# A hybrid Mamba-2 and Conformer layer on eight cores: the Conformer convolution as banded matrices over token phases, and the scan's decay taken by ScalarE out of PSUM

## The chip, the cores and the metric

One Trainium2 chip; the same program runs on its 8 cores (core pair 2b, 2b+1 holds prompt b, each core half of its tokens, and each core also holds 16 of the 128 sample sequences). The time of a run is that of the slowest core in device microseconds. Each core has a matrix engine (TensorE, PE in the rows; its weight loads are PEld), VectorE (DVE), ScalarE (ACT), GpSimd (POOL) and SyncE (SP), which here only issues DMAs.

## The reference, cut to what matters

One layer: RMSNorm, one input projection whose columns feed two branches, one output projection, a residual, then a gated MLP with a short convolution. The two branches:

```
xbc = silu(causal_dwconv(xbc, width 4));  dt = softplus(dt + dt_bias)
cs  = cumsum(dt * A) within a chunk
L[i, j] = exp(cs[i] - cs[j]) for j <= i, else 0          # per head
y = (C B^T * L) (x dt) + (C h_prev) exp(cs);  h = h * exp(cs[-1]) + B^T (x dt exp(cs[-1] - cs))
...
u = cf_a * sigmoid(cf_g)                                  # 2048 channels
u = causal_dwconv(u, width 31, 30 older rows given)       # per channel
u = silu(layernorm(u over channels))
out = concat(rmsnorm(y * silu(z)), u) @ w_out
```

## The kernel before, in words

Channels lie on the 128 partitions and tokens along the free dimension: a core computes 1024 prompt tokens (plus a halo) and 64 sample tokens, 1120 columns in all (`TM`). Weights are streamed as blocks of 128 output channels by GpSimd's queue, with a cast to bf16, into `NSL` = 5 slots (`ask`; one block may be loaded when the block `NSL` earlier has been used). Each engine's program is written out by hand (`program_pe`, `program_act`, `program_dve`, `program_pool`, `program_sp`); engines run their lists in order and meet by counters (`Count`).

The stages, in order:

- Norm of the prefix (the 1024 tokens ahead of the core's own), then 20 strips of projection for the prefix (`prefix_strip`, 32 matmuls of 512 columns each; PORDER), each followed on VectorE by four taps of the short convolution (`taps`). From the ninth strip on, two prefix chunks per strip are turned (`prefix_state`: five transposes, line 393 and 394), scaled by VectorE (line 999 and 1000) and summed into the prefix's state (`prefix_sum`, line 405). PE stands in order: strip, turn, sum of the chunk before, turn, sum; the two turns use one PSUM bank, 6.
- 24 strips of projection for the core's own tokens (`x_strip`, XORDER), with the last eight prefix chunks behind the first two.
- The Conformer stage: for each of 16 channel strips k, the gate g and the value a in three pieces each (`conf_gemm`, 16 matmuls of 373 columns a piece; ScalarE makes the sigmoid, VectorE the product u, `conf_u`), and the convolution v (`conf_conv`): 31 matmuls with a diagonal matrix for one tap each, for three tiles of 342 columns, and 31 of 64 columns for the samples. GpSimd builds the 31 diagonals (`build_diag`, 128 x 3968). Between these pieces stand the items of the scan, dealt out evenly by `conformer_order` (160 groups over 144 pieces): A (turn a chunk, spread cs over heads: `chunk_A`), E (the decay), B (outputs and state: `chunk_B`), q (an old sample state: `old_state`), h (GpSimd prepares such a state: `prepare`, line 1276 to 1282).
- The scan's decay: TensorE spreads cs[i] over partitions into two PSUM banks, VectorE subtracts cs[j] per head and takes the minimum with 0 (line 1081, 8 instructions a chunk), ScalarE takes one exp over all 8 heads (line 819), VectorE multiplies with the masked C B^T (line 1089).
- SyncE loads and stores the sample states (`load_state`, line 1376 and 1400) in the order of the q items. Ahead of the first loads stands one copy from DRAM to DRAM of the older convolution rows, `o_cfold`, 2048 rows by 16 samples of 26 values each.
- The z gate and LayerNorm (`z_stage`), the output projection (`out_stage`), the MLP.

## Time and profile before

| | |
|---|---|
| Runs shown | 3021.59, 3026.03 and 3389.02 us, median 3026.03 |
| Profiled execution | 3021.43 us; span of its slowest core 3020.3 us |
| PE / PEld / DVE / ACT / POOL busy | 82% / 50% / 46% / 22% / 15% of the span |
| Chain that ended last | PE 77%, DVE 9% |
| Spans of the 8 cores | 3000.6 to 3020.3 us, mean granted clock 0.90 |

Busy shares are of the whole span, over stages with different limits. The granted clock (PEclk) is a share of full speed: 1.00 is 2.4 GHz, 0.50 is 1.2 GHz, a value between them is a mix of the two over the stretch. The 1.1 us between the span and the execution's time lie outside the instructions. The run of 3389.02 us is no measure of this program's work and is not used.

### The profile page before, as it was taken

How to read it: one execution, taken by the hardware profiler on the slowest of the kernel's cores; microseconds unless marked ns; L12 is line 12 of the kernel's file. 1: busy time of each engine (PE TensorE's matmuls, PEld its weight loads, DVE VectorE, ACT ScalarE, POOL GpSimd, SP SyncE). 2: the span in 40 equal slices, each digit the busy share in tenths (PEclk: the TensorE clock that was granted, in tenths of full speed). 3: DMA queues.
4: the chain of work that ended last, by engine and by line, in shares of the span. 5: the costliest groups of instructions: out<-in, count | busy, mean ns of one | idle time of the engine just before them, and what ended most of it. 6: DMA issues, size and time to landing. Idle time of an engine off the chain costs nothing.

```text
span 3020.3 us, 43857 instructions; the slowest of 8 cores (3000.6 to 3020.3 us)
## 1 busy us (share of the span) xinstructions
PE 2485.4 (82%) x16252; PEld 1507.4 (50%) x16252; DVE 1385.5 (46%) x2330; ACT 666.5 (22%) x1429; POOL 449.7 (15%) x529
## 2 busy tenths in 40 slices
PE   3856669920679788887888899999999999999995
PEld 1322346610445455554554456646656665666663
DVE  3653336620355555556524521156642555245523
ACT  3431123310112121212126500022210222022211
POOL 0000000000444434434310000000000000000000
PEclk9977769955789889998899899989999999999997
DMA  7421115499432323233222454434444444444433
GB/s 205 112 47 28 28 23 89 76 32 22 80 81 62 85 68 81 62 71 78 75 40 43 88 129 70 70 61 75 76 69 73 76 75 67 71 81 75 71 62 130
DMA packets 132175, 219.45 MB, mean 73 GB/s; under 512 B 74016, under 2 KB 76448, under 8 KB 130592
## 3 DMA queue, kind: packets, MB, share of 16 engines
q0 software_dynamic: 37552, 133.64, 26.6%
q1 hardware_dynamic: 94416, 83.01, 15.5%
q8 instruction: 134, 2.20, 0.3%
q14 instruction: 73, 0.60, 0.1%
HBM read 320.60 MB, written 33.04 MB: 117 GB/s over the span
## 4 chain that ended last, share of the span: by engine, by line
PE 77%; DVE 9%; another core or an unknown queue 5%; issue 4%; ACT 3%; POOL 1%; DMA 1%; DVEq 0%; ACTq 0%; POOLq 0%; SPq 0%
PE pb L351 23%; PE pb L595 22%; PE pb L609 11%; PE pb L516 7%; PE pb L580 4%; PE pb L576 4%; DVE arena L962 2%; DVE arena L955 1%; PE pb L491 1%; DVE arena L1081 1%; DVE arena L1196 1%; DVE arena L1251 1%; PE pb L520 1%; DMA arena<-wdt 1%
## 5 line engine op out<-in xcount | busy, mean ns | idle before, releaser
L351 PE MATMUL pb<-arena 128*128 128x364 bf16 (+5 forms) x4096 | 788.2, 356 | 3.8 <-ACT arena L831 3.7
L595 PE MATMUL pb<-arena 128*128 128x363 bf16 (+1 forms) x4128 | 653.7, 320 | 4.6 <-DVE arena L1210 2.4
L351 PEld LDWEIGHTS pb<-arena 128*128 128x128 bf16 x4096 | 423.8, 105 | 347.3 <-issue 114.7
L595 PEld LDWEIGHTS pb<-arena 128*128 128x128 bf16 x4128 | 404.4, 98 | 253.5 <-issue 22.7
L962 DVE SCALAR_TENSOR_TENSOR arena<-arena 128x1120 f32<-128x1120 bf16 (+2 forms) x304 | 416.4, 1370 | 31.7
L609 PE MATMUL pb<-arena 128*128 128x363 bf16 (+1 forms) x2064 | 327.1, 321 | 12.9 <-DVE arena L1238 11.8
L959 DVE TENSOR_SCALAR arena<-arena 128x1120 f32<-128x1120 bf16 (+2 forms) x130 | 111.5, 857 | 392.1 <-ACT arena L878 230.5
L609 PEld LDWEIGHTS pb<-arena 128*128 128x128 bf16 x2064 | 203.7, 99 | 133.7 <-issue 18.1
L516 PE MATMUL pb<-arena 128*128 128x342 bf16 x1488 | 228.9, 312 | 6.5 <-POOL arena L1294 6.3
L488 PE MATMUL pb<-arena 128*128 128x4 bf16 x256 | 15.5, 165 | 228.1 <-POOL arena L1282 162.2
L871 ACT CAST arena<-pb 128x364 bf16<-128x364 f32 (+1 forms) x172 | 79.8, 464 | 518.4 <-PE pb L595 518.4
L1244 DVE TENSOR_TENSOR arena<-pb,arena 128x363 f32<-128x363 f32 x144 | 77.1, 536 | 249.9 <-PE pb L609 249.9
L516 PEld LDWEIGHTS pb<-arena 128*128 128x128 bf16 x1488 | 143.4, 98 | 84.5 <-issue 11.8
L1263 POOL DMA_DIRECT2D arena<-w_in x92 | 51.0, 557 | 860.9 <-PE pb L351 679.5
L1263 POOL DMA_DIRECT2D arena<-w_up x86 | 45.6, 530 | 601.4 <-PE pb L595 511.2
L580 PE MATMUL pb<-arena 128*128 128x363 bf16 (+1 forms) x768 | 130.5, 318 | 4.5 <-DVE arena L1196 4.4
L488 PEld LDWEIGHTS pb<-arena 128*128 128x128 bf16 x256 | 13.6, 98 | 240.9 <-issue 237.9
L576 PE MATMUL pb<-arena 128*128 128x363 bf16 (+1 forms) x768 | 130.5, 325 | 0.1
L1294 POOL TENSOR_TENSOR arena<-arena 128x3968 bf16<-128x3968 bf16 x16 | 109.2, 6824 | 89.9 <-PE pb L520 88.8
L1202 DVE TENSOR_TENSOR arena<-pb,arena 128x363 f32<-128x363 f32 (+1 forms) x48 | 25.5, 536 | 204.8 <-PE pb L580 204.8
L852 ACT ACTIVATE arena<-arena 128x1090 bf16<-128x1090 f32 x32 | 35.6, 1112 | 334.9 <-DVE arena L1202 236.2
L1115 DVE COPY arena<-pb 128x16 f32<-128x16 f32 x64 | 10.7, 167 | 210.6 <-PE pb L488 210.6
(183 smaller groups left out, 2328.9 us busy)
## 6 DMA issues: line engine op xcount, KB each, us to landing
arena<-w_in POOLq DMA_DIRECT2D x92, 512.0 KB, 5.2
arena<-w_up POOLq DMA_DIRECT2D x86, 512.0 KB, 5.3
arena<-st_ssm SPq DMA_DIRECT2D x64, 256.0 KB, 2.8
o_sssm<-arena SPq DMA_DIRECT2D x64, 256.0 KB, 2.1
arena<-w_out POOLq DMA_DIRECT2D x32, 512.0 KB, 6.4
arena<-w_down POOLq DMA_DIRECT2D x32, 448.0 KB, 4.8
arena<-xmt SPq DMA_DIRECT2D x5, 1792.0 KB, 8.3
arena<-xres SPq DMA_DIRECT2D x16, 545.0 KB, 16.0
```

Source lines behind the costliest of these rows:

```text
L351: m = e.matmul(pb[b][:, 0:n], lhsT=w, rhs=x, start=(j == 0), stop=(j == len(pieces) - 1))
L516: m = e.matmul(pb[b][:, 0:n], lhsT=diag[:, i, :], rhs=pr[:, c0 + i:c0 + i + n], start=(i == 0), stop=(i == 30))
L576: e.matmul(pb[b][:, 0:n], lhsT=wa[:, j, :], rhs=cfm[:, j, c0:c0 + n], start=(j == 0), stop=False)
L580: m = e.matmul(pb[b][:, 0:n], lhsT=wb[:, j, :], rhs=xc[:, j, c0:c0 + n], start=False, stop=(j == 15))
L595: m = e.matmul(pb[b][:, 0:n], lhsT=wv[:, j, :], rhs=h2T[:, j, c0:c0 + n], start=(j == 0), stop=(j == 15))
L609: m = e.matmul(pb[b][:, 0:n], lhsT=wv[:, j, :], rhs=gv[:, j, c0:c0 + n], start=(j == 0), stop=(j == s1 - s0 - 1))
L871: e.copy(out=fpre[j][:, c0:c0 + w], in_=pb[b][:, 0:w]).then_inc(ACT.sem, ACT.up((key, "pre", t)))
L959: e.tensor_scalar(out=a[:, 0:ncol], in0=pr[:, 0:ncol], scalar1=w[0], scalar2=w[ntap], op0=ALU.mult, op1=ALU.add).then_inc(DVE.sem, DVE.up())
L962: e.scalar_tensor_tensor(out=a[:, 0:ncol], in0=pr[:, i:i + ncol], scalar=w[i], in1=a[:, 0:ncol], op0=ALU.mult, op1=ALU.add).then_inc(DVE.s ...
L1244: e.tensor_tensor(out=x1[:, k, 2 + c0:2 + c0 + n], in0=pb[BK["d", p, k, t]][:, 0:n], in1=x1[:, k, 2 + c0:2 + c0 + n], op=ALU.add).then_inc ...
L1263: e.dma_start(out=wsl[i % NSL][:, 0:nk * 128], in_=W[name][idx]).then_inc(WL[i % NSL].sem, WL[i % NSL].up(None, 16))
L1294: e.tensor_tensor(out=diag, in0=ident.unsqueeze(1).to_broadcast([128, 31, 128]), in1=pcf[:, k, 0:31].unsqueeze(2).to_broadcast([128, 31, 1 ...
```

## The change

Five things change together.

- **Convolution.** Tokens are split by their position modulo 8 (the phase). `conf_u` writes u by phase into `ub` (8 phases x 213 columns); SyncE stores `ub` to DRAM (`scr_u`), waits for that, and loads it back in 8 DMAs such that 128 partitions hold 16 channels x 8 phases. There the 31 taps are 5 shifts of a banded 128 x 128 matrix: 8 channel groups x 5 matmuls of 209 columns replace 93 of 342 and 31 of 64. GpSimd builds the bands in two halves (`build_band`, 128 x 2560 each, from taps that SyncE loads for each strip). ScalarE adds the bias into `ob` (16 instructions a strip instead of 3), which goes through DRAM (`scr_v`) and 8 more DMAs back to channels on partitions. The convolution of strip k stands in two halves inside strip k + 1, after its third and its sixth piece; `conformer_order` now deals 160 groups over 128 pieces.
- **Decay.** TensorE first adds -1e30 for later tokens to each of the two banks (one matmul of 456 columns), then cs[i]; ScalarE takes the exp out of PSUM per head with -cs[j] as its bias (8 instructions a chunk). VectorE's 8 subtractions are gone.
- **Prefix states.** Two turns stand ahead of a strip and the two sums behind it, in banks 6 and 5; they begin one strip later, and the last ten stand at the first five strips of the core's own tokens. XORDER changes with it.
- **`o_cfold`.** It is copied whole (rows of 480 values, one run each) and after the Conformer stage; the host takes the part it needs.
- **Memory.** `NSL` is 4. GpSimd asks for the two blocks of a strip at once. The LayerNorm and the z stage read phases (an extra small piece for the samples), the tiles of z and of the projections after it are 344, 344 and 402 columns instead of 364, 363 and 363; several tensors move to other places.

```diff
-CT = [(0, 374), (374, 373), (747, 373)]
-YT = [(0, 364), (364, 363), (727, 363)]
+CT = [(0, 376), (376, 376), (752, 368)]
+YT = [(0, 344), (344, 344), (688, 402)]
-NSL = 5
+NSL = 4
...
+            tl.insert(5, ("v", k - 1, 1))
+            tl.insert(3, ("v", k - 1, 0))
...
+            if i >= 9:
+                out += [("turn", *divmod(2 * (i - 9) + c, 8)) for c in range(2)]
             out.append(("strip", s, i))
+            if i >= 9:
+                out += [("sum", *divmod(2 * (i - 9) + c, 8)) for c in range(2)]
-            if i >= 8:
-                out += [("state", (i - 8) // 4, 2 * ((i - 8) % 4) + c) for c in range(2)]
...
-            for i in range(31):
-                m = e.matmul(pb[b][:, 0:n], lhsT=diag[:, i, :], rhs=pr[:, c0 + i:c0 + i + n], start=(i == 0), stop=(i == 30))
+                    for q in range(5):
+                        o = ((2 * pair + j) * 5 + q) * 128
+                        m = e.matmul(pb[b][:, j * 209:(j + 1) * 209], lhsT=band[:, o:o + 128], rhs=vb[:, g, q:q + 209], start=(q == 0), stop=(q == 4))
...
-                claim(4 + half, (DVE, ("seg", g, c, half)))
+                claim(4 + half, (ACT, ("E", g, c, half)))
+                later = far[0:r, 0:r] if c < 9 else far_s[0:r, 0:r]
+                e.matmul(pb[4 + half][0:r, 0:4 * r].rearrange("p (a b) -> p a b", a=4), lhsT=ident[0:r, 0:r], rhs=later.unsqueeze(1).to_broadcast([r, 4, r]), start=True, stop=False)
...
-                e.activation(out=seg[0:r, 0:8 * r], in_=seg[0:r, 0:8 * r], func=AF.Exp).then_inc(ACT.sem, ACT.up(("E", a, b)))
+                        e.activation(out=seg[0:r, h * r:(h + 1) * r], in_=pb[4 + half][0:r, q * r:(q + 1) * r], func=AF.Exp,
+                                     bias=ncs[0:r, b, 8 * a + h:8 * a + h + 1], scale=1.0).then_inc(ACT.sem, ACT.up(("E", a, b, half)))
...
-        e.dma_start(out=o_cfold.rearrange("k p (q r) -> (k p) q r", r=26), in_=st_cfc.rearrange("k p (q r) -> (k p) q r", r=30)[:, :, 4:30]).then_inc(D2D.sem, D2D.up("all", 16))
...
+                e.dma_start(out=scr_u[a], in_=ub.rearrange("p h m -> p (h m)")).then_inc(UW.sem, UW.up(a, 16))
                 store_new(("c", a), o_cf[a], 94)
+                e.wait_ge(UW.sem, UW.of(a))
+                src = scr_u[a].rearrange("(g f) (h m) -> g h f m", g=8, h=8)
+                for g in range(8):
+                    e.dma_start(out=vb[:, g, :], in_=src[g]).then_inc(UR.sem, UR.up(a, 16))
...
+        e.dma_start(out=o_cfold.rearrange("k p c -> (k p) c"), in_=st_cfc.rearrange("k p c -> (k p) c")).then_inc(D2D.sem, D2D.up("all", 16))
```

On PE in the prefix stage, around the eleventh strip, before: the strip's matmuls (line 351, 512 columns), then a turn (L393, L394), the sum of the chunk before (L405), a second turn and its sum.

```order
L351 MATMUL pb<-arena 128x512 x15
L393 MATMUL pb<-arena 128x128 [waits dve_done]
L393 MATMUL pb<-arena 128x128 x3
L394 MATMUL pb<-arena 128x128
L405 MATMUL pb<-arena 128x512 [waits dve_done]
L393 MATMUL pb<-arena 128x128 [waits dve_done]
L393 MATMUL pb<-arena 128x128 x3
L394 MATMUL pb<-arena 128x128
L405 MATMUL pb<-arena 128x512 [waits dve_done]
L351 MATMUL pb<-arena 128x512 [waits weights_landed1,act_done]
```

The same place now (L382 is the strip, L424 and L425 the turn, L431 the sums):

```order
L424 MATMUL pb<-arena 128x128 [waits dve_done]
L424 MATMUL pb<-arena 128x128 x3
L425 MATMUL pb<-arena 128x128
L424 MATMUL pb<-arena 128x128 [waits dve_done]
L424 MATMUL pb<-arena 128x128 x3
L425 MATMUL pb<-arena 128x128
L382 MATMUL pb<-arena 128x512 [waits weights_landed3,act_done]
L382 MATMUL pb<-arena 128x512 x15
L382 MATMUL pb<-arena 128x512 [waits act_done]
L382 MATMUL pb<-arena 128x512 x15
L431 MATMUL pb<-arena 128x512 [waits dve_done] x2
```

The whole strip now stands between the turns of two chunks and the sums that wait for VectorE.

On SyncE's queue at the end of a Conformer strip, before: the new convolution rows out (`o_cf`), the next older rows in (`st_cfc`), and the sample states.

```order
L1376 DMA arena<-st_ssm 128x512 [waits new_state_stored2]
L1363 DMA o_cf<-arena 128x94 [waits dve_done]
L1349 DMA arena<-st_cfc 128x480 [waits pool_done]
L1400 DMA o_sssm<-arena 128x512 [waits dve_done]
L1376 DMA arena<-st_ssm 128x512 [waits new_state_stored0]
```

The same place now:

```order
L1490 DMA scr_v<-arena 128x1160 [waits act_done]
L1493 DMA arena<-taps 128x320 [waits pool_done]
L1452 DMA arena<-scr_v 128x1x145 [waits convolved_written]
L1452 DMA arena<-scr_v 128x1x145 x7
L1499 DMA o_sssm<-arena 128x512 [waits dve_done]
L1458 DMA arena<-st_ssm 128x512 [waits new_state_stored0]
L1499 DMA o_sssm<-arena 128x512 [waits dve_done]
L1458 DMA arena<-st_ssm 128x512 [waits new_state_stored1]
L1478 DMA scr_u<-arena 128x1704 [waits dve_done,pool_done]
L1438 DMA o_cf<-arena 128x94 [waits dve_done]
L1485 DMA arena<-scr_u 128x1x213 [waits phases_written,pe_done]
L1485 DMA arena<-scr_u 128x1x213 x7
```

Two round trips through DRAM now stand among the sample states, in the same list, and in one of them SyncE itself waits for its own store (`phases_written`).

On PE between two pieces of a strip, before, one tile of the convolution with its neighbours (L456 and L462 are the end of A, L488 and L491 an old state):

```order
L462 MATMUL pb<-arena 114x114 [waits dve_done]
L462 MATMUL pb<-arena 114x114 x3
L516 MATMUL pb<-arena 128x342 [waits act_done]
L516 MATMUL pb<-arena 128x342 x30
L488 MATMUL pb<-arena 128x4 [waits dve_done,pool_done]
L488 MATMUL pb<-arena 128x4 x3
L491 MATMUL pb<-arena 128x512 [waits dve_done]
```

And now, the first half of a convolution (L546), the chunk's decay with the added -1e30 (L487, L490), a piece (L382) and an old state (L516, L519):

```order
L546 MATMUL pb<-arena 128x209 [waits phases_landed,pool_done,act_done]
L546 MATMUL pb<-arena 128x209 x9
...
L482 MATMUL pb<-arena 128x114 x3
L487 MATMUL pb<-arena 114x456 [waits dve_done]
L490 MATMUL pb<-arena 114x114 x4
L487 MATMUL pb<-arena 114x456 [waits dve_done]
L490 MATMUL pb<-arena 114x114 x4
L382 MATMUL pb<-arena 128x376 [waits act_done]
L382 MATMUL pb<-arena 128x376 x15
L516 MATMUL pb<-arena 128x4 [waits act_done,pool_done]
```

The convolution waits for the data's return from DRAM and for GpSimd's band, and an old state now waits for ScalarE (which frees the decay's banks) where it waited for VectorE.

## Rows read from the trace of the kernel before

**Rows 1.** Busy time by stage, us (count); then granted clock, DMA share, GB/s.

```profile
core 4: us, PE busy (x) PEld busy (x) DVE busy (x) ACT busy (x) POOL busy (x), PEclk, DMA share, GB/s
...
156.00:366.00 210.00, 127.49 (x548) 56.65 (x547) 88.22 (x131) 36.00 (x48) 6.35 (x12) 0.79 0.19 32
366.00:447.00 81.00, 58.21 (x374) 38.44 (x374) 24.33 (x50) 13.26 (x32) 1.05 (x2) 0.64 0.09 15
...
606.00:626.00 20.00, 14.98 (x107) 9.41 (x108) 11.90 (x34) 6.74 (x11) 1.68 (x3) 0.78 1.11 35
626.00:770.00 144.00, 0.71 (x8) 0.28 (x6) 1.70 (x2) 1.94 (x3) 2.63 (x4) 0.51 1.35 30
770.00:1545.00 775.00, 647.91 (x4960) 404.50 (x4960) 438.05 (x972) 150.02 (x250) 323.38 (x291) 0.89 0.29 72
1545.00:1723.00 178.00, 148.35 (x887) 84.59 (x885) 64.34 (x121) 100.02 (x173) 8.47 (x16) 0.96 0.28 48
1723.00:3020.00 1297.00, 1239.08 (x7826) 768.87 (x7824) 558.72 (x735) 233.67 (x655) 85.29 (x161) 0.97 0.44 80
```

**Rows 2.** Who waited for whom over the span: us, times, longest us.

```profile
POOL arena L1276 <- DMA arena<-st_ssm: 242.5, 19, 154.2
...
PE pb L488 <- POOL arena L1282: 162.2, 6, 143.3
...
PE pb L393 <- DVE arena L1000: 84.6, 18, 8.4
...
PE pb L488 <- DVE arena L1081: 54.4, 16, 6.4
```

**Rows 3.** DMA issues: queue, count, KB each, median us to landing.

```profile
arena<-w_in POOLq DMA_DIRECT2D x92, 512.0 KB, 5.2
...
arena<-st_ssm SPq DMA_DIRECT2D x64, 256.0 KB, 2.8
...
o_cfold<-st_cfc SPq DMA_DIRECT2D x1, 3328.0 KB, 162.0
```

**Rows 4.** PE in order of time, prefix strips: start, duration, idle before it.

```profile
77.21 7.07 PE L351 MATMUL pb<-arena 128*128 128x512 bf16 x32
...
279.66 9.31 PE L351 MATMUL pb<-arena 128*128 128x512 bf16 x32
288.81 0.39 PE L393 MATMUL pb<-arena 128*128 128x128 bf16 x4
...
289.09 0.38 PE L405 MATMUL pb<-arena 128*128 128x512 bf16 x1
295.69 0.58 PE L393 MATMUL pb<-arena 128*128 128x128 bf16 x4 [6.22 <-DVE arena L1000]
```

**Rows 5.** In order of time, one Conformer strip: start, duration, engine.

```profile
1008.01 0.39 SPq L1376 DMA_DIRECT2D arena<-st_ssm  x1
...
1010.29 4.69 PE L516 MATMUL pb<-arena 128*128 128x342 bf16 x31
...
1020.17 1.41 PE L520 MATMUL pb<-arena 128*128 128x64 bf16 x31
...
1022.38 2.70 PE L351 MATMUL pb<-arena 128*128 128x374 bf16 x16
```

**Rows 6.** Groups by line and shape: busy us, mean ns, idle before.

```profile
L1294 POOL TENSOR_TENSOR arena<-arena 128x3968 bf16<-128x3968 bf16 x16 | 109.2, 6824 | 89.9 <-PE pb L520 88.8
...
L1081 DVE TENSOR_SCALAR arena<-pb,arena 114x114 f32<-114x114 f32 x288 | 73.1, 324 | 0.0
...
L1282 POOL TENSOR_TENSOR arena<-arena 128x512 f32<-128x512 f32 x64 | 68.1, 1064 | 9.5
...
L819 ACT ACTIVATE arena<-arena 114x912 f32<-114x912 f32 x36 | 34.4, 957 | 63.7 <-DVE arena L1081 63.7
...
L801 ACT ACTIVATE arena<-pb,arena 128x342 bf16<-128x342 f32 x32 | 17.5, 547 | 152.0 <-PE pb L516 78.6 <-PE pb L488 73.5
```

More of the change, by code:

```diff
@@ L627, in program_pe @@
                 norm_tile(a)
-            elif kind == "state":
-                prefix_state(a, b)
+            elif kind == "turn":
+                prefix_turn(a, b)
+            elif kind == "sum":
+                prefix_sum(a, b)
             else:
```

347 lines of the change are left out of this document (216 added, 131 removed).

## The prediction, as it stood before the changed kernel ran

> **What bounds the kernel now.** I read the busy time and the granted clock by stage first. TensorE is the bound nearly everywhere, but not alone. In the last 1297 us it is busy for 1239 at a clock of 0.97 [rows 1]: there only its own work counts, and the change leaves that as it was. Three stretches are different, and they are the ones that the change touches.
>
> Between 626 and 770 us no engine works: TensorE is busy for 0.7 us of 144, while the DMA share reads 1.35 [rows 1]. The list of waits names the cause from both ends: TensorE waits once for 143.3 us for GpSimd's prepared state, and GpSimd in turn 154.2 us for a load of `st_ssm` [rows 2]. Such a load lands in 2.8 us; what stood ahead of it is `o_cfold`, which took 162.0 us [rows 3].
>
> From 156 to 447 us the prefix states are made. TensorE is busy for 127.5 of 210 us and 58.2 of 81, at clocks of 0.79 and 0.64 [rows 1], and its largest wait there is the turn behind VectorE's scaling, 84.6 us in 18 times [rows 2]. The picture of one strip shows how: turn, sum, then 6.22 us of nothing, because VectorE is at the strip's taps before it comes to the scaling. The strip's 32 matmuls take 9.31 us after such pauses and 7.07 us where there are none [rows 4]: the wait costs twice.
>
> From 770 to 1545 us (with 606 to 626 ahead of it) runs the Conformer stage: 663 us busy, 132 idle, clock 0.89 [rows 1]. One piece of projection takes 2.70 us, a strip's convolution 3 x 4.69 + 1.41 = 15.5 us [rows 5].
>
> **The change part by part.** The sum is made against the profiled execution, 3021.4 us: its span of 3020.3 and 1.1 us around it. The median of the runs shown, 3026.0, is 0.15% above that, so the two may be read alike.
>
> *`o_cfold`.* The copy moves behind the stage and becomes 2048 long runs in place of 32768 short ones. At the first loads SyncE now has only the taps, one small load, in front. The first load is issued at the same place and is needed some 10 us later, against 2.8 us to land and about 3 us of GpSimd; nothing else is late there, since TensorE's next wait in the list is of another kind. **-143 us.** At its new place the copy lies beside the z stage, whose DMA share is 0.28 [rows 1].
>
> *Prefix states.* The turn now runs ahead of the strip's 7 us of matmuls and the sums behind it, so VectorE has a strip's time for 2 x 0.9 us of scaling. It still does the preceding strip's taps first; that is about 8 us from the end of one strip to the end of its scaling, an estimate, against 7.07 + 0.7 us on TensorE (the 0.7 us is a turn and its sum, from the start of 288.81 to the end of 289.09 + 0.38 [rows 4]). The two are so close that the wait shrinks to little but not below zero slack. The most that can go is the wait, 84.6 us [rows 2], and the slow clock: 127.5 x (1 - 0.79) + 58.2 x (1 - 0.64) = 47.7 us [rows 1], together 132. The least: half of that, 66, if VectorE turns out to be the pacer. I take **-120**, near the upper end, because in the row the pause is wholly VectorE's order and not its load (88 us busy of 210 [rows 1]); about 12 us stay for the norm tile that VectorE does in between and for waiting on ScalarE's silu at the first chunk of each of four groups.
>
> *Convolution on TensorE.* 40 matmuls of 209 columns a strip. By the rows one of 342 columns takes 4.69 / 31 = 0.151 us and one of 64 takes 1.41 / 31 = 0.045 [rows 5], so by a straight line 0.10 us each, 4.0 us a strip in place of 15.5: 16 x 11.5 = -184 us of work. The added -1e30 costs two matmuls of 456 columns in each of 36 chunks (and two shorter in four), 0.2 us each by the same line: +15. Busy time goes from 663 to 494, or 31 us a strip at the old mix of clocks.
>
> *The trip through DRAM.* This is the new wait, and nothing in the trace shows it; I bound it from rows. From the end of a strip's last piece: VectorE's product about 2 us (estimate), SyncE's issue 0.39 [rows 5], the store of 436 KB between 2.8 us (256 KB) and 5.2 us (512 KB) [rows 3], then 8 loads whose issues take 8 x 0.39 = 3.1 us. Each load has 128 runs of 426 B. At best the last lands 2.8 us after its issue. At worst all 1024 runs cost what the short runs of `o_cfold` did: 162.0 us x 16 queues / 32768 = 79 ns each, which is 5.1 us if they spread over 16 and 10.1 if over 8, and the landing on top. So the convolution can start 11 to 20 us after the strip's end; I take 15.5, the middle, since the bounds have no row nearer to either. What lies over it is three pieces, 8.1 us, and some four scan items, about 12 us in all: a wait of some 3 us a strip. GpSimd's band comes second: by the straight line through 512 and 3968 elements (1064 and 6824 ns [rows 6]) a half band of 2560 takes 4.5 us, is built only when the other half has been used, and queues behind the prepared states; I leave 2 us a strip for it. Behind SyncE's own wait for its store stand the next sample states' store and load, and for those GpSimd and then TensorE's old states wait.
>
> *Decay.* VectorE loses 8 x 0.25 = 2.0 us a chunk (73.1 us in 288 [rows 6]); ScalarE's one exp of 957 ns becomes 8 of 114 columns: at least 0.96 us in all, at most 8 x 0.38 = 3.1 us by the line from 912 to 342 columns (957 and 547 ns [rows 6]). The chain of a chunk is thus 0 to 2 us shorter. But the banks come free only after ScalarE's exp, which queues behind its sigmoid or the 16 small copies of a convolution. The 54.4 us for which old states waited for VectorE [rows 2] change their name rather than go. Nought, between -50 and +50.
>
> *The stage.* I count one strip as a loop: 15.5 us to the start of its convolution, then 4.0 for that, three pieces (8.1), the other half of the scan's work (5), the band (2) and the wait for ScalarE (2): 37 us. With 11 and 20 us it is 33 and 41. Against this stands TensorE's work and the old idle time, 494 + 132 = 626. The last strip has nothing to cover its trip and its second band, about 22 us. So 16 x 37 + 22 = 614 us in place of 795: **-181** (33 and 41 give -245 and -117).
>
> *z stage.* Its first sums wait for the last strip's way back, a second trip of 12 to 17 us of which one strip of z (8.1 us) covers a part, and LayerNorm has 16 more small pieces on ScalarE and VectorE, beside 30 us in which TensorE is idle anyhow [rows 1]: **+10**, between 0 and 20.
>
> *The rest.* Four slots in place of five: a block lasts three pieces, 8.1 us, three blocks ahead are 24 us against 5.2 us to land [rows 3]: nought; were that cover gone, each of some 240 blocks would show up to 5 us. The new tile widths have the same sum.
>
> 3021.4 - 143 - 120 - 181 + 10 = **2587 us**.
>
> **The rivals.**
>
> *The loads back use half of the DMA engines.* The trace of before has no such load. If the 1024 runs lie on 8 queues, the trip is 2 + 0.4 + 4 + 10.1 + 2.8 = 19 us, the strip 40.5, the stage 670: 2643. For it: the DRAM side of each load has 8 phases outermost. Against: the 79 ns come from runs with DRAM on both sides. The Trainium skill ("DMA: Bandwidth & Descriptors", section on why a DMA increments its semaphore by 16) says that a DMA is spread over the largest number up to 16 that divides the slowest dimension on both sides, here 8, and its Specifications ask for runs of 512 B for full rate; both speak for this rival, and no run here shows either yet. Chance 0.28 (between 2630 and 2720).
>
> *The trip is covered.* If store and loads take 11 us, TensorE's work and a little waiting set the pace, 31 to 33 us a strip: with 32, 16 x 32 + 22 = 534 in place of 614, so 2507. For it, the 2.8 us to land of a load four times as large [rows 3]; against it, the 54.4 us behind VectorE [rows 2], whose cause only changes its name. Chance 0.15.
>
> *VectorE paces the prefix.* Then the gain there is the lower bound, 66 in place of 120: 2641. Chance 0.07.
>
> *The change does not do what it says at the first state.* Should any other transfer stand in front of it, 143 us come back: 2730. Chance 0.03.
>
> *Slower than before.* The short runs themselves become the bound: 2048 a strip, 256 on each of 8 queues. The kernel is slower from the point at which a strip takes 37 + 434 / 16 = 64 us, that is from 250 ns a run, three times the 79 ns of `o_cfold`; at 260 ns it takes 3060. For it, that the weights' and the states' transfers share the queues; against it, the measured 79 ns. Chance 0.03.
>
> **How the numbers follow.** My own case (2540 to 2630) has 0.44. The range 2480 to 2690 holds it, most of the half-engine case (up to 43 us a strip), most of the covered one and the slow prefix: 0.8 together. Times within 2% of before (2960 to 3087, about what a measurement of this kernel can tell from no change) need nearly the slow case; above them it needs all of it. The slow case is split between them, 0.01 and 0.02, and 0.01 more for within 2% comes from the tail of the half-engine case. Faster by over 2%: 0.96; same 0.02; slower 0.02.
>
> **What would show it.** In the changed profile: no stretch without work after 626 us of old time, and `st_ssm` landing in a few us from the first. In the prefix, strips at 7.1 us and the sums (L431) with no wait over 1 us. In the Conformer stage, 33 to 41 us a strip, the convolution's first matmul (L546) waiting for `scr_u` by a few us in most strips; if it waits for GpSimd's band (L1366) instead, or the old states (L516) for ScalarE by more than 4 us in most chunks, the sum may hold but its step is wrong. Loads of `scr_u` that land in 3 us each speak for the covered case, in 8 or more for the half-engine case. I am wrong if the clock in that stage falls below 0.8, if the z stage grows by over 20 us, or if the last 1297 us change by more than 1%.

## The result, and the profile of the changed kernel

The changed kernel takes 2753.6 us (median of 2750.57, 2753.61 and 3089.71), 0.910 of before, interval 0.906 to 0.914. It is faster, as forecast, but 167 us above the 2587 forecast and 64 above the range. Executions in which one die showed a lower clock, the 3089.71 among them, are left out of every comparison; a difference below is the median of a run's other executions against 2752, that of the changed kernel's other two.

Busy time by stage of the changed kernel, as in [rows 1]:

```profile
core 5: us, PE busy (x) PEld busy (x) DVE busy (x) ACT busy (x) POOL busy (x), PEclk, DMA share, GB/s
...
156.00:350.00 194.00, 173.44 (x1071) 98.28 (x1070) 126.79 (x200) 59.48 (x106) 10.38 (x19) 0.91 0.34 55
350.00:487.00 137.00, 135.09 (x873) 85.14 (x871) 96.61 (x93) 49.95 (x146) 8.97 (x17) 1.00 0.46 78
487.00:520.00 33.00, 24.41 (x155) 13.84 (x156) 16.31 (x27) 10.91 (x28) 18.02 (x18) 0.74 0.28 72
520.00:1256.00 736.00, 502.04 (x3646) 320.79 (x3644) 381.47 (x673) 219.71 (x723) 383.37 (x312) 0.81 0.43 108
1256.00:1275.00 19.00, 6.18 (x36) 3.20 (x33) 1.60 (x5) 3.94 (x7) 0.53 (x1) 0.76 0.75 145
1275.00:1459.00 184.00, 149.56 (x878) 85.47 (x877) 77.94 (x138) 103.83 (x199) 7.91 (x15) 0.91 0.32 60
```

| Stretch | Before | Now | Difference | Forecast |
|---|---|---|---|---|
| prefix and the core's own strips (156 to 606; now to 487) | 450 | 331 | -119 | -120 |
| stall for the first state (626 to 770) | 144 | none | -144 | -143 |
| Conformer stage (the rest to 1545; now 487 to 1256) | 795 | 769 | -26 | -181 |
| z stage (to 1723; now to 1459) | 178 | 203 | +25 | +10 |
| output and MLP (to the end) | 1297 | 1294 | -3 | 0 |

Nearly all of the miss lies in the Conformer stage: 155 of 167 us; the z stage has 15. TensorE works in the Conformer stage for 24.4 + 502.0 = 526 us, and for 243 it doesn't, at a granted clock of 0.81 where it was 0.89.

In the prefix, TensorE in order of time (as in [rows 4]) is what was forecast: the strip takes 7.07 us, and the sums (L431) follow without a wait; over the whole prefix they wait for VectorE for 1.1 us.

```profile
192.75 7.07 PE L382 MATMUL pb<-arena 128*128 128x512 bf16 x32
199.65 0.59 PE L431 MATMUL pb<-arena 128*128 128x512 bf16 x2
```

Who waited for whom in the Conformer stage (us, times, longest), TensorE, GpSimd and SyncE in turn. L546 is the convolution, L516 an old state, L476 the start of A; GpSimd's L1377 takes the older rows, L1346 prepares an old state, L1366 builds a band:

```profile
PE pb L546 <- DMA arena<-scr_u: 80.5, 12, 14.2
PE pb L516 <- ACT arena L860: 33.8, 21, 3.5
PE pb L476 <- DVE arena L1170: 33.0, 17, 6.3
PE pb L516 <- POOL arena L1352: 31.3, 8, 7.6
PE pb L516 <- DVE arena L1180: 27.2, 19, 2.6
PE pb L546 <- POOL arena L1366: 16.2, 5, 5.9
...
POOL arena L1377 <- DMA arena<-st_cfc: 129.3, 11, 18.9
POOL arena L1346 <- DMA arena<-st_ssm: 110.0, 25, 14.7
POOL arena L1366 <- DMA arena<-taps: 69.5, 10, 11.4
...
SPq L1498 <- DVE arena L1182: 174.5, 26, 15.3
SPq L1489 <- ACT arena L836: 142.7, 14, 23.9
...
SPq L1480 <- DMA scr_u<-arena: 56.1, 16, 6.7
```

Six names hold 222 of the 243 us for which TensorE waits, and the largest is a third. GpSimd waits 309 us for three kinds of load that land in 3 to 5 us (medians): they stand in SyncE's list behind what SyncE itself waits for. The chain that ended last, by engine as a share of the span, had 77% on TensorE before and now reads:

```profile
PE 68%; DMA 8%; DVE 7%; SPq 5%; ACT 4%; issue 4%; POOL 3%; DVEq 0%; ACTq 0%; POOLq 0%
```

Within the Conformer stage it lies on TensorE's pieces for 11.0% and on the half convolutions for 6.2%, against 11.5% on SyncE's issues of the loads of u (`scr_u`), 9.1% on the store of u, 6.8% and 6.0% on the loads of older rows and of sample states. One strip, SyncE's issues and the two half convolutions of it:

```profile
714.52 0.32 SPq L1478 DMA_DIRECT2D scr_u<-arena  x1
...
719.25 5.60 SPq L1485 DMA_DIRECT2D arena<-scr_u  x8
724.95 1.45 SPq L1424 DMA_DIRECT2D arena<-st_cfc  x1
...
732.63 3.66 PE L546 MATMUL pb<-arena 128*128 128x209 bf16 x20 [7.25 <-DMA arena<-scr_u]
...
748.58 1.97 PE L546 MATMUL pb<-arena 128*128 128x209 bf16 x20
...
760.46 0.32 SPq L1478 DMA_DIRECT2D scr_u<-arena  x1
```

From store to store a strip takes 46 us here and 47.2 on average (520.1 to 1228.7 us, 15 strips); 17.1 of these lie between the store and the convolution, 30.1 behind it. The same 20 matmuls take 3.66 us behind the wait, at a granted clock of 0.50, and 1.97 where TensorE worked before, at 1.00.

### The profile page after: what moved, and what is told of

Read it like the earlier page. It is cut to its first block, busy times and chain, and to the rows that moved or that the text cites. A ratio compares the mean times of both kernels' runs of the same rounds, so it can differ in the third digit from the quotient of the medians.

```text
span 2752.6 us, 42189 instructions; the slowest of 8 cores (2716.0 to 2752.6 us)
## 1 busy us (share of the span) xinstructions
PE 2320.2 (84%) x15004; PEld 1415.2 (51%) x15004; DVE 1345.9 (49%) x2047; ACT 747.2 (27%) x1949; POOL 522.4 (19%) x561
## 4 chain that ended last, share of the span: by engine, by line
PE 68%; DMA 8%; DVE 7%; SPq 5%; ACT 4%; issue 4%; POOL 3%; DVEq 0%; ACTq 0%; POOLq 0%
PE pb L626 24%; PE pb L382 18%; PE pb L640 12%; PE pb L611 4%; PE pb L607 4%; SPq L1485 3%; DMA scr_u<-arena 3%; DMA arena<-st_cfc 2%; PE pb L546 2%; DMA arena<-st_ssm 2%; SPq L1452 1%; ACT arena L860 1%; DVE arena L1154 1%; POOL arena L1366 1%; DVE arena L1266 1%
## 5 line engine op out<-in xcount | busy, mean ns | idle before, releaser
L382 PE MATMUL pb<-arena 128*128 128x376 bf16 (+6 forms) x4096 | 756.4, 346 | 5.7 <-ACT arena L873 5.7
L626 PE MATMUL pb<-arena 128*128 128x344 bf16 (+1 forms) x4128 | 651.8, 318 | 4.6 <-DVE arena L1280 2.4
L382 PEld LDWEIGHTS pb<-arena 128*128 128x128 bf16 x4096 | 415.4, 103 | 318.0 <-issue 68.5
L626 PEld LDWEIGHTS pb<-arena 128*128 128x128 bf16 x4128 | 399.8, 97 | 256.2 <-issue 21.7
L640 PE MATMUL pb<-arena 128*128 128x363 bf16 (+1 forms) x2064 | 329.3, 323 | 13.1 <-DVE arena L1308 13.1
L640 PEld LDWEIGHTS pb<-arena 128*128 128x128 bf16 x2064 | 204.4, 99 | 135.4 <-issue 20.0
L917 ACT CAST arena<-pb 128x344 bf16<-128x344 f32 x172 | 76.9, 447 | 495.2 <-PE pb L626 495.2
L546 PE MATMUL pb<-arena 128*128 128x209 bf16 x640 | 96.6, 331 | 96.7 <-DMA arena<-scr_u 80.5
L1366 POOL TENSOR_TENSOR arena<-arena 128x2560 bf16<-128x2560 f32 x32 | 147.0, 4594 | 95.0 <-DMA arena<-taps 69.5
L546 PEld LDWEIGHTS pb<-arena 128*128 128x128 bf16 x640 | 78.1, 128 | 113.0 <-issue 104.1
L611 PE MATMUL pb<-arena 128*128 128x344 bf16 (+1 forms) x768 | 130.8, 317 | 3.6 <-DVE arena L1266 3.4
L607 PE MATMUL pb<-arena 128*128 128x344 bf16 (+1 forms) x768 | 130.3, 323 | 0.0
L1154 DVE TENSOR_TENSOR arena<-arena 114x912 bf16<-114x912 f32 (+1 forms) x40 | 93.4, 2334 | 75.0 <-ACT arena L860 75.0
L1272 DVE TENSOR_TENSOR arena<-pb,arena 128x344 f32<-128x344 f32 (+1 forms) x48 | 25.5, 535 | 204.0 <-PE pb L611 204.0
L611 PEld LDWEIGHTS pb<-arena 128*128 128x128 bf16 x768 | 74.4, 97 | 52.7 <-issue 9.8
L814 ACT CAST arena<-arena 128x512 bf16<-128x512 f32 x36 | 22.3, 620 | 286.7 <-DVE arena L1170 250.0
```

What stands on the lines that cost most here:

```text
L382: m = e.matmul(pb[b][:, 0:n], lhsT=w, rhs=x, start=(j == 0), stop=(j == len(pieces) - 1))
L546: m = e.matmul(pb[b][:, j * 209:(j + 1) * 209], lhsT=band[:, o:o + 128], rhs=vb[:, g, q:q + 209], start=(q == 0), stop=(q == 4))
L607: e.matmul(pb[b][:, 0:n], lhsT=wa[:, j, :], rhs=cfo[j][:, c0:c0 + n], start=(j == 0), stop=False)
L611: m = e.matmul(pb[b][:, 0:n], lhsT=wb[:, j, :], rhs=xc[:, j, c0:c0 + n], start=False, stop=(j == 15))
L626: m = e.matmul(pb[b][:, 0:n], lhsT=wv[:, j, :], rhs=h2T[:, j, c0:c0 + n], start=(j == 0), stop=(j == 15))
L640: m = e.matmul(pb[b][:, 0:n], lhsT=wv[:, j, :], rhs=gv[:, j, c0:c0 + n], start=(j == 0), stop=(j == s1 - s0 - 1))
```

## The experiments

### The two terms that came out

`cfold_only` and `prefix_undone` measure one part each.

```diff
 cfold_only (in the kernel before: one line moved)
-        e.dma_start(out=o_cfold..., in_=st_cfc...[:, :, 4:30])
         for i in range(3):
             load_state(i)
...
+        e.dma_start(out=o_cfold..., in_=st_cfc...[:, :, 4:30])
         e.wait_ge(PE.sem, PE.of(("z", 15, 2)))
 prefix_undone (in the changed kernel)
+            out.append(("strip", s, i))
             if i >= 9:
                 out += [("turn", *divmod(2 * (i - 9) + c, 8)) for c in range(2)]
-            out.append(("strip", s, i))
-            if i >= 9:
                 out += [("sum", *divmod(2 * (i - 9) + c, 8)) for c in range(2)]
...
```

> The kernel before with one line moved: the copy o_cfold, in its old form of 32768 short runs, stands behind the Conformer stage instead of ahead of the first sample states. By my prediction the stretch without work between 626 and 770 us goes and nothing takes its place: 3021 - 143 = 2878, between 2870 and 2890 us. If the short runs only move (beside the z stage, whose weights share the queues): 2890 to 2950.

Measured: 2880.6 us (one execution), 137 below before in the same session (3013.9 to 3041.0, median 3018).

> The changed kernel with one part undone: the two turns of the prefix states stand behind the strip again, straight ahead of the sums that wait for VectorE's scaling. My term for that part is -120 us, with bounds 66 and 132: 2820 to 2885 us. If the gain in the stretch from 156 to 606 us (450 us before, 331 after) comes from moving work to later strips and not from the order: 2755 to 2790 us.

Measured: 2870.8 and 2873.6 us, ratio to before 0.953 (0.951 to 0.955): +120 against the changed kernel. Both terms were the size forecast, and the order of turn and strip alone makes the second.

### Four cuts into the way through DRAM

```diff
 one_dma: channel 8f + g; one store, one load, twice a strip
-                e.dma_start(out=scr_u[a], in_=ub...)
-                for g in range(8): e.dma_start(out=vb[:, g, :], in_=src[g])
+                e.dma_start(out=scr_u[a].rearrange("(h c m) -> c h m", h=8, c=128), in_=ub)
+                e.dma_start(out=vb..., in_=scr_u[a].rearrange("(p x) -> p x", p=128))
 early_loads: SyncE's list
+                load_old(("c", a + 1), st_cfc[a + 1], 480)
                 e.dma_start(out=scr_u[a], ...)
...
-                load_old(("c", a + 1), st_cfc[a + 1], 480)
...
+                e.dma_start(out=taps_t, in_=d_taps[a + 1])
                 e.wait_ge(ACT.sem, ACT.of(("conv", a, 1, 1)))
                 e.dma_start(out=scr_v[a], ...)
-                e.dma_start(out=taps_t, in_=d_taps[a + 1])
 late_conv
-            tl.insert(5, ("v", k - 1, 1)); tl.insert(3, ("v", k - 1, 0))
+            tl.insert(6, ("v", k - 1, 1)); tl.insert(4, ("v", k - 1, 0))
 warm: ahead of the wait for scr_u
+                        for _ in range(48):
+                            e.matmul(pb[b][:, 0:209], lhsT=ident, rhs=hT[:, 0, 0:209], start=True, stop=True)
```

> The changed kernel with each way through DRAM as one store and one load: channel 8f + g instead of 16g + f in group g, so that the two scratch tensors lie by phase and the load back is one run of 3408 B per partition (one issue in place of eight, twice a strip). In the changed kernel a strip takes 47.2 us, 17.1 from the store of u to the convolution and 30.1 for the rest. Theory 1 (SyncE's list is the loop: 16 issues of 0.60 us a strip and what queues behind them): the way to the convolution falls from 17.1 to about 10 us, the 80 us of waits on scr_u go, a strip takes 40 to 42 us, 2640 to 2675 us in all. Theory 2 (the short runs of the loads are slow to land, the issues do not matter): about the same time, but a load of scr_u lands in 3 us where eight took 7 behind their last issue. Theory 3 (GpSimd, the old states and a slow clock set the second half of a strip): the wait moves to GpSimd's band and the old states, 2720 us or more.

> The changed kernel with two small loads moved up in SyncE's list: the next older rows (st_cfc) ahead of the store of u, the next taps ahead of the wait for the convolution's last evacuation. GpSimd waits 129 us for the first and 70 for the second now. Theory 1 (SyncE's list): these waits go, GpSimd's decay and prepared states come sooner, and of TensorE's waits for them (33 us at chunk A behind VectorE's state, 31 us for prepared states, 16 for the band) about half go, 2700 to 2725 us. Theory 2 (only the trip itself counts): GpSimd waits less, but TensorE only waits longer for scr_u, 2740 to 2755 us.

> The changed kernel with the two halves of a strip's convolution one piece later (after the fourth and after the sixth piece of the next strip). If the way through DRAM is what a strip waits for (theories 1 and 2), one piece more lies over it, about 4 us with its scan items, and of the 80 us of waits on scr_u 50 to 70 go: 2680 to 2710 us. If the loop closes through SyncE's list (theory 1 alone), the later second half pushes the store of the result, the taps and GpSimd's band back by as much, and TensorE waits there instead: 2730 to 2760 us. If GpSimd and the clock set the pace (theory 3): no change, 2740 to 2755.

> The changed kernel with 48 matmuls of 209 columns, whose result is thrown away, on TensorE ahead of each strip's wait for scr_u (about 4.8 us at the upper clock, in a wait of 6 to 7 us in 12 strips of 16): TensorE is no longer idle there. Theory of the clock (the low clock after each wait makes the second half of a strip some 4 us longer: a half convolution takes 3.66 us after the wait and 1.97 where the clock is up): 2690 to 2720 us, granted clock in the stage up from 0.81 to 0.87 or more. Rival (the rest of the loop is not TensorE's work but a chain through SyncE and GpSimd, and a faster TensorE waits longer): 2740 to 2765 us with the clock up all the same.

| Run | Measured, us | Against 2752 | Ratio to before (interval) | Range it falls in |
|---|---|---|---|---|
| `one_dma` | 2747.1, 2747.5 | -5 | not stated | theory 3 by time; the wait moved to A behind VectorE's state (33 to 66 us), not to the band |
| `early_loads` | 2732.6, 2735.7 | -18 | 0.906 (0.903 to 0.909) | between those of its two theories |
| `late_conv` | 2748.8, 2755.1 | 0 | 0.912 (0.908 to 0.916) | theory 3, and SyncE's list |
| `warm` | 2760.4 (one execution) | +8 | not stated | the rival to the clock |

The ratios overlap with that of the changed kernel (0.906 to 0.914), so that -18 us is not clearly a gain. No theory fits all four. In `early_loads` GpSimd's wait of 129 us for the older rows became one of 45 us for the store of u, and its wait for sample states grew from 110 to 182 us. `one_dma` did not shorten the way: from the store to the convolution it is 17.6 us, where 10 was expected. Its transfers in the stage (KB, median us to landing) show the store in runs of 426 B at 8.2 us:

```profile
scr_u<-arena SPq DMA_DIRECT2D x16, 426.0 KB, 8.2
arena<-scr_u SPq DMA_DIRECT2D x16, 426.0 KB, 6.0
```

The store of the changed kernel, in runs of 3408 B:

```profile
scr_u<-arena SPq DMA_DIRECT2D x16, 426.0 KB, 4.5
```

The Trainium skill ("DMA: Bandwidth & Descriptors", Specifications) has 512 B as the least run for full rate, with a read-modify-write below. The trace agrees in that the store in the shorter runs landed later; how the hardware wrote them no row shows.

`late_conv` is the telling one. Its waits of TensorE have no `scr_u` any more, 80 us less, and the time stands, because five others grew:

```profile
PE pb L476 <- DVE arena L1170: 55.1, 16, 7.1
PE pb L516 <- ACT arena L860: 51.0, 20, 3.5
PE pb L516 <- POOL arena L1352: 50.0, 11, 6.5
PE pb L516 <- DVE arena L1180: 29.0, 11, 4.5
PE pb L546 <- POOL arena L1366: 27.6, 5, 13.9
```

And `warm` raises the clock of the stage to 0.86, where it is 0.81 in the changed kernel, without a gain:

```profile
487.00:1256.00 769.00, 582.01 (x4540) 396.59 (x4539) 395.65 (x698) 229.39 (x749) 399.61 (x329) 0.86 0.41 106
```

In the four strips in which the changed kernel has no wait for `scr_u`, the added matmuls are extra work, some 4.8 us each, so a small gain of the clock could lie hidden under them; the 30 to 60 us of its theory could not. So neither the wait on the data nor the low clock sets the pace by itself. Both stand where TensorE meets a loop that runs through other engines, as the chain above shows.

### Taking whole parts away

```diff
 one_early_late = one_dma + early_loads + late_conv
 no_trip: u is not stored and not loaded, vb is zero
-                e.wait_ge(UR.sem, UR.of(k))
+                e.wait_ge(DVE.sem, DVE.of("ub"))
 no_band: only the first half band is built, no later taps are loaded
-            elif kind == "v" and (a, b) != (NK - 1, 1): build_band(...)
...
-                    e.wait_ge(POOL.sem, POOL.of(("band", a, 1)))
-                    e.dma_start(out=taps_t, in_=d_taps[a + 1])
 no_trip_band = no_trip + no_band
 dve_decay: the decay as in the kernel before
```

> The three edits of the first runs at once: one store and one load a way, the two small loads moved up, the convolution one piece later. Alone they gave -6, -18 and 0 us, and each time other waits of TensorE grew by what the one aimed at lost. If they were limbs of one loop through SyncE's list, of which each edit cut one and left the rest, together they give much more than their sum: a strip falls from 47 to 40 us or less, 2640 us or less in all. If the hand-overs of the scan between the engines set the pace (chunk by chunk, with less TensorE work between them than before), the sum is what comes: 2715 to 2745 us.

> The changed kernel without the way of u through DRAM: no store of u, no loads back, no waits for them; the convolution reads a buffer of zeros (so this kernel leaves the convolution's input out; its matmuls, bands, evacuation and the second way, of its result, stay). Theory of the trip (store, issues, loads and what queues behind them in SyncE's list are the loop): a strip takes 36 to 39 us, 2590 to 2630 us in all. Theory of the scan's hand-overs: the waits on scr_u (80 us) turn into waits for the scan's engines, 2690 to 2750 us. Theory of GpSimd (band and prepared states): about 2690 too, with TensorE waiting for the band.

> As the run without the way of u, and also without the bands of GpSimd but the first (all strips use that one; the taps are not loaded either). GpSimd loses 31 x 4.54 = 141 us of 383, and VectorE the stretches in which its product with the masked C B^T takes 4 to 5 us beside a band in place of 1.1. Theory of the trip: as without the way, 2580 to 2630 us, nothing more from the band. Theory of GpSimd: 40 us or more below the run without the way. Theory of the scan's hand-overs: 2680 us or more even now.

> The changed kernel without the bands of GpSimd but the first (all strips use that one, and the taps are not loaded; the way of u through DRAM stays). Without the way of u the bands were worth 105 us. If both costs add up (each lies in its own half of a strip): 2640 to 2660 us. If one hides under the other: 2700 us or more, the waits on scr_u growing by what the waits on GpSimd lose.

> The changed kernel with the decay as before: no added -1e30, VectorE subtracts cs[j] and takes the minimum with 0 in 8 instructions a chunk, ScalarE takes one exp over all heads. My prediction put this part of the change at 0, between -50 and +50 us. Theory of the trip: VectorE's 73 us more lie in TensorE's waits, 2745 to 2770 us. Theory of the scan's hand-overs: the chain of a chunk gets 1 to 2 us longer and so 36 chunks 36 to 72, 2785 to 2825 us; if ScalarE's queue (exp behind the 16 copies of a convolution) was the slower way, 2700 to 2740.

| Run | Measured, us | Against 2752 | Ratio to before (interval) |
|---|---|---|---|
| `one_early_late` | 2711.8 (one execution) | -40 | not stated |
| `no_trip` | 2653.1, 2654.0 | -98 | 0.880 (0.878 to 0.883) |
| `no_band` | 2683.1 (one execution) | -69 | not stated |
| `no_trip_band` | 2547.6, 2549.3 | -204 | 0.845 (0.843 to 0.848) |
| `dve_decay` | 2768.3 (one execution) | +16 | not stated |

The three edits together gave 40 us, against 23 for their sum and the 110 or more expected of one loop with three limbs. `no_trip` and `no_band` fall between the ranges of their theories. `no_trip_band`, 105 us below `no_trip`, is what the theory of GpSimd has, and `dve_decay` what that of the trip has. No single part is the cause.

Way and bands together are worth 204 us, 37 more than the sum of each alone: each hides part of the other. Without both, TensorE's waits for `scr_u` and for the band are gone, and these are the largest left (the one for `scr_v` lies in the z stage):

```profile
PE pb L516 <- ACT arena L860: 47.4, 22, 4.6
PE pb L476 <- DVE arena L1170: 19.3, 16, 2.1
PE pb L558 <- DMA arena<-scr_v: 11.6, 1, 11.6
PE pb L516 <- POOL arena L1351: 10.4, 8, 4.2
```

A band costs more than its 4.5 us on GpSimd; in `no_band`, SyncE's wait for the band and the taps' load are gone too. In the changed kernel VectorE's product with the masked C B^T (L1154), which takes 1.1 us at the median, and GpSimd's band (L1366) at the same moment:

```profile
742.26 5.16 DVE L1154 TENSOR_TENSOR arena<-arena 114x912 bf16<-114x912 f32 x1
...
741.93 4.54 POOL L1366 TENSOR_TENSOR arena<-arena 128x2560 bf16<-128x2560 f32 x1
```

The product ends at 747.42, 0.95 us after the band's end at 746.47, which is about its own time: it seems to have stood still until then. By group (busy us, mean ns, idle before), the product in the changed kernel and in `no_band`:

```profile
L1154 DVE TENSOR_TENSOR arena<-arena 114x912 bf16<-114x912 f32 (+1 forms) x40 | 93.4, 2334 | 75.0 <-ACT arena L860 75.0
```

```profile
L1154 DVE TENSOR_TENSOR arena<-arena 114x912 bf16<-114x912 f32 (+1 forms) x40 | 47.0, 1174 | 62.9 <-ACT arena L860 62.9
```

The Trainium skill ("SBUF — State Buffer", section "SBUF: two separate sides") has a cause for it: one pair of ports is shared by VectorE and GpSimd, and when a VectorE instruction with two inputs in SBUF meets a GpSimd instruction that reads SBUF, whoever starts first holds the pair for its whole instruction. The trace agrees: the product reads two tensors of SBUF, and the band began 0.33 us ahead of it. Behind the product stand, in VectorE's list, the copies on which TensorE's next old state waits.

### Versions with all of the work

```diff
 band_dma: bands written out in DRAM, 64 loads into three slots
-            e.tensor_tensor(out=band..., in0=delta..., in1=taps_t..., op=ALU.mult)
+            e.dma_start(out=band[:, n % 3 * 1280:n % 3 * 1280 + 1280], in_=d_band[n])
 best1 = band_dma + one_dma + early_loads + late_conv
 trip_act: ScalarE's list, with late_conv; one load of the same runs
+        def load_u(k):
+            e.wait_ge(UW.sem, UW.of(k))
...
+            e.dma_start(out=vb, in_=scr_u[k].rearrange("(f g) (h m) -> h f g m", g=8, h=8))
...
+            if kind == "a" and b == 2:
+                e.wait_ge(DVE.sem, DVE.of(("u", a, 2)))
...
+                e.dma_start(out=scr_u[a], in_=ub...)
+            elif kind == "a" and b == 0 and a:
+                load_u(a - 1)
 trip_act_band = trip_act + band_dma
```

> The changed kernel with the bands written out in DRAM and loaded instead of built: 64 loads of 128 x 1280 by GpSimd's queue (cast on the way) into three slots, four a strip; no taps, no products on GpSimd. All of the work is done. GpSimd loses 145 us of products and gets 64 issues of about 0.55 us. If the bands cost through GpSimd's order and through VectorE beside it, this comes to the time without bands plus 10 to 40 us for 42 MB more to read: 2650 to 2690 us. If it is transfers that the stage lacks (the DMA share is 0.43 there), the loads of states and of scr_u land later and nothing is won, 2730 to 2780 us.

> The loaded bands together with the three edits on the way through DRAM (one store and one load a way, the older rows earlier, the convolution one piece later). By the runs so far (-42 us for the three, -105 for the bands): 2590 to 2640 us if they add, 2650 to 2690 if the store of u in short runs, 8.2 us instead of 4.5, and the larger transfers get in each other's way.

> The changed kernel with the way of u issued by ScalarE: the store at the end of a strip, one load (of the same 1024 runs) two pieces later, so that nobody waits at the head of a list for the store to land; ScalarE also stores the convolution's result right behind its evacuation, the result comes back in one load, and the convolution stands one piece later. SyncE keeps the sample states and the small loads. Theory of the list (the way costs because states, older rows and taps stand behind it): nearly all of the 100 us that the run without the way gave, 2650 to 2690 us. Theory of the transfers (the runs of 426 B slow the others): 2710 to 2750 us, and loads of st_ssm that still land in 4 us or more.

> As trip_act, and the bands loaded from DRAM instead of built by GpSimd. If the list and GpSimd's products were the two causes: towards the 2548 us of the run without both, 2570 to 2630 us, with the 42 MB more as the rest. If the transfers lack room: no faster than trip_act, 2650 to 2720 us.

| Run | Measured, us | Against 2752 | Ratio to before (interval) |
|---|---|---|---|
| `band_dma` | 2729.2, 2732.4 | -21 | 0.905 (0.901 to 0.909) |
| `best1` | 2690.6 to 2692.0 | -61 | 0.892 (0.888 to 0.896) |
| `trip_act` | 2680.3 to 2698.0 | -61 | 0.891 (0.888 to 0.894) |
| `trip_act_band` | 2703.6 to 2708.1 | -44 | 0.898 (0.896 to 0.900) |

Loading the bands is no cure: with 42 MB more to read, 48 of the 69 us of `no_band` are lost again, and on top of `trip_act` the loaded bands cost 17 us. Taking the way of u out of SyncE's list gives 61 of the 98 us of `no_trip`. That run also has the later convolution, the older rows loaded earlier, and the way of the result on ScalarE with one load back, so what the list alone is worth is not separated. It comes out at the upper end of the theory of the list (2650 to 2690 us), with loads of sample states that land in 3.3 us where 3.9 stood in the changed kernel. What is left in `trip_act` has one large name:

```profile
PE pb L516 <- ACT arena L877: 104.3, 27, 7.1
```

### The last name

```diff
 q_act (on trip_act) and q_only (on the changed kernel)
-            claim(5, (DVE, ("yq", g, q))) ... claim(4, (DVE, ("hq", g, q)))
+            claim(7, (DVE, ("yq", g, q))) ... claim(6, (DVE, ("hq", g, q)))
 e_first (on q_act)
-            a, b = [("A", g, c)], [("E", g, c)]
+            a, b = [("A", g, c), ("E", g, c)], []
```

> trip_act with the old states in banks 7 and 6 (free between a chunk's exp of cs and its outputs) instead of 5 and 4, which ScalarE's exp of the decay frees; nothing else changes. If that wait is a cause: 80 to 100 of the 104 us go, 2590 to 2620 us. If it is only where TensorE meets a chain through the prepared states and VectorE, the wait takes another name there: 2660 to 2700 us.

> The changed kernel with the old states in banks 7 and 6 instead of 5 and 4, nothing else. There 34 us of TensorE's waits are for ScalarE's exp and 27 for VectorE's copy of the state ahead. If causes: 2690 to 2720 us. If SyncE's list sets the pace, as trip_act says, the old states then wait for GpSimd and the convolution for scr_u: 2735 to 2755 us.

Measured: 2691.2 to 2698.4 us for `q_act` (ratio 0.892, 0.888 to 0.897), the same as `trip_act`; 2758.7 and 2766.6 for `q_only` (+11; 0.914, 0.907 to 0.921), a little above both of its ranges and the same as the changed kernel within the interval. Again the wait only took another name, VectorE's copy. In `q_act`:

```profile
PE pb L516 <- DVE arena L1197: 91.1, 26, 7.0
```

One strip of `q_act` in order of time shows what is behind it (L546 is the half convolution, L849 its evacuation, L490 the last operands of the exp, L877 the exp, L1171 the product, L1197 the copy, L516 the old state):

```profile
729.62 0.59 PE L490 MATMUL pb<-arena 96*114 96x114 bf16 x4
730.00 3.70 PE L546 MATMUL pb<-arena 128*128 128x209 bf16 x20
...
732.05 0.37 ACT L849 ACTIVATE arena<-pb,arena 128x129 bf16<-128x129 f32 x1 [2.68 <-PE pb L546]
...
735.32 2.08 ACT L877 ACTIVATE arena<-pb,arena 114x114 f32<-114x114 f32 x8 [0.56 <-ACT arena L850]
...
737.57 1.91 DVE L1171 TENSOR_TENSOR arena<-arena 114x912 bf16<-114x912 f32 x1 [6.44 <-ACT arena L877]
...
739.40 0.16 DVE L1197 COPY arena<-pb 128x16 f32<-128x16 f32 x1
...
739.82 0.24 PE L516 MATMUL pb<-arena 128*128 128x4 bf16 x4 [3.06 <-DVE arena L1197]
```

The operands of the exp were ready at 730.2. ScalarE came to it at 735.3, since the evacuations of a convolution that had not run yet stood ahead of it in its list.

> q_act with one word of the order changed: a chunk's decay (E) stands right behind its A instead of one group later, on ScalarE and VectorE, so that no half convolution comes between them. If the chain A, convolution, evacuation, exp, product, copy, old state is what is left: 60 to 90 us of the waits go, 2600 to 2640 us. If any order leaves the same sum, because the hand-overs of a chunk simply take that long with so little TensorE work between them: 2670 to 2700 us.

Measured: 2616.4, 2618.9 and 2627.2 us, ratio to before 0.868 (0.866 to 0.871): 76 below `q_act`, 133 below the changed kernel, and the fastest here that does all of the work. From store to store a strip takes 38.6 us. TensorE's largest waits in its stage:

```profile
PE pb L516 <- DVE arena L1197: 36.1, 12, 6.1
PE pb L546 <- DMA arena<-scr_u: 30.2, 4, 11.0
PE pb L476 <- DVE arena L1187: 27.5, 10, 3.3
```

The wait for the copy falls from 91 us to 36, and this time no other grows by more than 7. So the order was a cause: the exp in the list of ScalarE, an engine that is busy for 30% of the stage (219.7 of 736 us in the changed kernel), and with it the product in VectorE's list, which the edit moves too. That the evacuations ahead of the exp are the part that counts is read from the strip above and not separated from the rest of the move. It is measured on top of `trip_act` and the other banks alone; what it gives in the changed kernel by itself was not tried.

## Why the prediction was wrong

**o_cfold (-143), prefix states (-120), decay (0), the rest (0).** Right in size: -144 in the trace and -137 alone; -119 in the trace (83 us of it idle time of TensorE and 36 busy time, where the forecast had at most 85 for the wait and 48 for the clock) and 120 when undone; 16 us slower with the old decay, inside the bounds of 50. The last 1297 us became 1294.

**Convolution on TensorE.** A half of 20 matmuls takes 1.97 us at the upper clock, as forecast (4.0 a strip), but 3.66 behind a wait, so L546 is busy for 96.6 us in all, 6.0 a strip. TensorE's work in the stage, forecast as 494 us, is 526. (The words ahead of the prediction put the second half behind the sixth piece; it stands behind the fifth.)

**The trip.** Forecast 15.5 us from the last piece, bounds 11 and 20. From the store it is 17.1 on average and the store mostly stands 1.3 us behind the piece, so about 18.5: inside the bounds, near the upper one. The store takes 4.5 us to land and the eight issues 5.1 to 7.6 (0.60 us each, not 0.39); the last load lands 5.3 us after its issue (median, 2.8 to 8.0). The wait on it was to be 3 us a strip and is 80.5 / 16 = 5.0. But this term is beside the point: `late_conv` removed the wait for nothing.

**The step that failed** is "I count one strip as a loop: 15.5 us to the start of its convolution, then 4.0 for that, three pieces (8.1), the other half of the scan's work (5), the band (2) and the wait for ScalarE (2): 37 us." The strip takes 47.2, about 10.6 more than these terms.

Term by term, the first part takes 17.1 us from the store, 1.6 more than in the sum. Behind it TensorE works for 22.6 us in place of 17.1 and stands for 7.5 in place of 4. Of the 5.5 us of work, 1.9 had no place in the sum, which places 29 of the 31 us that I had counted; 1.9 it had placed in the first part (12 us, where TensorE did 10.1); the other 1.7 go with a clock of 0.79.

But the runs show that the loop isn't one chain on TensorE with two small waits in it. It runs through five lists that are each worked off in order:

- I priced the band at 2 us a strip. The bands are worth 69 us alone, 4.3 a strip, and 105 without the way. VectorE's stalled product and GpSimd's list are where the traces show it.
- I named "the next sample states' store and load" behind SyncE's wait and gave them no price. The way is worth 98 us, and 61 of these came back in the run that took it out of SyncE's list, with the other edits of that run.
- I named the exp that queues behind "the 16 small copies of a convolution" and gave the wait for ScalarE 2 us a strip. I wrote that the 54.4 us of old states behind VectorE "change their name rather than go" and left it at that. Putting the exp ahead of the evacuations, with VectorE's product behind it, gave 76 us on top of `trip_act` and the other banks. That the hand-overs of the scan have less to lie under, with 15.5 us of diagonal matmuls gone from each strip, is my reading; no run puts such work back.

Two of the prediction's own signs came out against it: a strip of 47.2 us where it had 33 to 41, and a z stage that grew by more than 20. A third was close, the stage's clock of 0.81 against 0.8.

**z stage.** +25, forecast +10, bounds 0 and 20: TensorE stands 12.8 us for the last `scr_v`, and the rest of the stage runs at a clock of 0.91 where the stage had 0.96.

**The rivals.** The condition of the first, loads back through half of the DMA engines, is what the traces show. A semaphore is the counter that a DMA raises as its parts land. In the changed kernel the semaphore of the loads of u rose in 9 updates a load (1152 for 128 loads), that of the store in 16 (256 for 16 stores). In `trip_act`, where one load fetches a whole strip, one of the 9 came 1.0 us after the issue and the other eight at 8.1 to 8.5 us (the fifth strip). So 8 landings stand against 16, and the way of 18.5 us is close to the 19 of that rival. But its time of 2643 is 110 us short, since a longer or shorter way did not decide. None of the other rivals came: the trip wasn't covered, the prefix was not slowed, no stall was left ahead of the first state, and the kernel was not slower.

What would have shown the miss beforehand was in the rows: VectorE, GpSimd and ScalarE were priced by their busy time and small allowances, not by the order of their lists, though [rows 2] had the hand-over of the old states as TensorE's largest wait in that stage even with 15.5 us of convolution a strip to lie under.

## What to carry to other kernels

When a stage is made of lists that several engines work off in order, and TensorE's waits have many names of a few us, don't add the waits up: take one away and see whether the sum falls. Here waits of 80 and 104 us were removed for nothing, while one item moved in the order gave 76 us. When long matmuls are replaced by short ones, ask what lay under them, and look in the list of every engine for an item that waits for TensorE ahead of one that doesn't.

## What was not expected of the hardware

A VectorE product of 1.1 us took 5.16 beside a GpSimd product and ended 0.95 us after it; over the stage this doubled the group's time, 47.0 to 93.4 us. The store of 426 KB in runs of 426 B landed in 8.2 us against 4.5 in runs of 3408 B, though it was one DMA with 16 updates of its semaphore in both. The issue of a load that gathers 128 runs took 0.60 us, where the store of u took 0.32; in `trip_act` the one that gathers all 1024 took 0.61, so eight issues were not shorter for being smaller. A clock of the stage raised from 0.81 to 0.86 by matmuls whose result is thrown away did not shorten the run (2760 us against 2752).
